# Another order of GpSimd's transfers in the expert stage of a two-block network

### Which function is being tuned?

```python
def hierarchical_moe(hn, rg_w, rg_b, re_w, re_b, w_gate, w_up, w_down):
    """Top-1 expert group, then top-2 gated-MLP experts inside the chosen group."""
    ...
    xs = jnp.take(xt, row_tok, axis=0).reshape(n_blocks, MOE_BLOCK, dm)

    def expert_block(args):
        xb, e = args
        return (jax.nn.silu(xb @ w_gate[e]) * (xb @ w_up[e])) @ w_down[e]

    ys = lax.map(expert_block, (xs, block_e)).reshape(n_rows, dm)
    ys = ys * row_gate[:, None].astype(ys.dtype)
    out = jnp.zeros((n_tok, dm), ys.dtype).at[row_tok].add(ys)
```

### Which lines change?

Within one round of GpSimd's loop, the load of the next up matrices becomes the first issue. The gather and the first adding transfer follow it, then the load of the gate matrices, then the second adding transfer. The load of the down matrices stays last. What each issue waits for, what is moved and the programs of all other engines stay as they were.

```diff
     for s in range(STEPS):
+        if s + 1 < STEPS:
+            pool_load(k, "up", s + 1)
         if s + 2 < STEPS:
             pool_gather(k, s + 2)
         if s > 0:
             pool_scatter(k, s - 1, 0)
-        if s + 1 < STEPS:
-            pool_load(k, "up", s + 1)
+        if s + 2 < STEPS:
+            pool_load(k, "gate", s + 2)
         if s > 0:
             pool_scatter(k, s - 1, 1)
-        if s + 2 < STEPS:
-            pool_load(k, "gate", s + 2)
         if s + 1 < STEPS:
             pool_load(k, "down", s + 1)
```

### What did one profiled run look like?

One profiled execution on the slowest core, in us unless ns is written; L12 is line 12 of the kernel. 1 busy time (PEld: TensorE's weight loads), 2 busy tenths in 40 slices (PEclk: granted clock), 3 DMA queues, 4 the chain that ended last, 5 costly groups with the idle time before them and its releaser, 6 DMA issues.

```text
span 3695.2 us, 42823 instructions
## 1 busy us (share of the span) xinstructions
PE 3592.0 (97%) x17403; PEld 2421.7 (66%) x17403; DVE 1753.5 (47%) x3232; ACT 1060.6 (29%) x1899; POOL 628.6 (17%) x639
## 2 busy tenths in 40 slices
PE   8999899999999999998999999999999997999998
PEld 4666568778888876665678888888764675333333
DVE  3666775455444446766854333333536654000002
ACT  2444333322222224443343222222130421111111
POOL 1121111111111102121111111111010001444443
PEclk9999999999999999999999999999999997999999
DMA  6001551222111140003612111111300124877643
GB/s 222 31 27 32 175 188 52 76 81 86 46 46 46 46 168 26 27 21 117 238 52 69 46 46 46 46 46 47 136 14 2 53 104 194 316 273 255 225 115 114
DMA packets 179057, 364.78 MB, mean 99 GB/s; under 512 B 38992, under 2 KB 108312, under 8 KB 172716
## 3 DMA queue, kind: packets, MB, share of 16 engines
q1 hardware_dynamic: 147484, 238.10, 18.8%
q0 software_dynamic: 29920, 123.28, 10.0%
q10 hardware_dynamic: 1456, 0.66, 0.1%
HBM read 521.86 MB, written 47.71 MB: 154 GB/s over the span
## 4 chain that ended last, share of the span: by engine, by line
PE 89%; DVE 5%; DMA 2%; ACT 1%; issue 1%; POOL 1%; SPq 0%; DVEq 0%; POOLq 0%; ACTq 0%
PE psum L226 70%; PE psum L3822 13%; PE psum L234 4%; DMA arena<-in_w_ada 1%; DVE arena L493 1%; DVE arena L1148 1%; DVE stat L1462 0%; PE psum L2962 0%; DMA weight_ring<-in_expert_w_up,be_i 0%; DMA arena<-in_expert_w_down,be_i 0%; DVE arena L434 0%; DVE arena L1207 0%; POOL stat L269 0%; PE psum L814 0%; PE psum L545 0%
## 5 line engine op out<-in xcount | busy, mean ns | idle before, releaser
L226 PE MATMUL psum<-arena_r,arena_r 128*128 128x512 f32 x4300 | 1365.1, 398 | 1.0 <-POOL weight_ring_r L2024 1.0
L226 PEld LDWEIGHTS psum<-arena_r,arena_r 128*128 128x128 f32 x4300 | 811.1, 189 | 200.5 <-issue 2.1
L226 PE MATMUL psum<-arena 128*128 128x128 f32 (+9 forms) x4026 | 828.0, 382 | 9.9 <-DVE arena L1229 3.8
L226 PEld LDWEIGHTS psum<-arena 128*128 128x128 f32 (+1 forms) x4026 | 505.2, 192 | 288.3 <-issue 195.3
L226 PE MATMUL psum<-arena_r,weight_ring_r 128*128 128x512 f32 x1472 | 527.8, 393 | 0.0
L2067 DVE TENSOR_TENSOR arena<-arena,psum 128x512 f32<-128x512 f32 x512 | 343.2, 686 | 247.5 <-PE psum L226 247.5
L226 PE MATMUL psum<-weight_ring_r,arena_r 128*128 128x512 f32 x1126 | 452.7, 402 | 0.0
L3822 PE MATMUL psum<-arena 128*64 128x512 f32 x1536 | 341.5, 597 | 5.0 <-DMA arena<-in_expert_w_gate,be_i 3.7
L2024 POOL TENSOR_TENSOR weight_ring_r<-weight_ring,arena_r 128x1024 fp32r<-128x1024 f32 x64 | 154.9, 2421 | 1115.8 <-ACT arena_r L1974 1115.8
L226 PEld LDWEIGHTS psum<-arena_r,weight_ring_r 128*128 128x128 f32 x1472 | 275.0, 188 | 64.8 <-issue 1.0
L2058 DVE TENSOR_TENSOR arena_r<-arena,arena_r 128x512 fp32r<-128x512 f32 x128 | 88.6, 692 | 471.1 <-ACT arena_r L2012 471.1
(11 more groups left out here) (426 smaller groups left out, 3375.0 us busy)
## 6 DMA issues: line engine op xcount, KB each, us to landing
arena<-in_w_ada SPq DMA_DIRECT2D x36, 1024.0 KB, 7.9
weight_ring<-in_w_mlp_up SPq DMA_DIRECT2D x32, 1024.0 KB, 5.3
weight_ring<-in_w_mlp_down SPq DMA_DIRECT2D x32, 1024.0 KB, 5.0
arena<-in_w_in SPq DMA_DIRECT2D x6, 2048.0 KB, 19.0
arena<-in_w_out SPq DMA_DIRECT2D x4, 2048.0 KB, 10.4
arena<-tmp_mixed SPq DMA_DIRECT2D x16, 512.0 KB, 3.3
arena<-in_w_ada SPq DMA_DIRECT2D x16, 512.0 KB
tmp_x_res<-arena SPq DMA_DIRECT2D x16, 512.0 KB, 2.7
```

Of the source, the lines that this page charges most:

```text
L226: i = self.nc.tensor.matmul(out, lhs, rhs, start=start and n == 0, stop=stop and n == len(pairs) - 1)
```

### How fast was the old version?

| what | before |
|---|---|
| median of 3 runs | 3696.75 us (3696.49 to 3699.42) |
| the profiled execution's own time | 3696.48 us |
| its span | 3695.2 us |
| expert stage in it, roughly | 3105 to 3670 us |
| PE busy over the whole span | 3592.0 us (97%) |
| PE busy, 3115 to 3200 us of the span; moved | 83.78 of 85 us; 297 GB/s |
| PE busy, 3200 to 3300; moved | 97.45 of 100 us; 302 GB/s |
| PE busy, 3300 to 3400; moved | 100.00 of 100 us; 242 GB/s |
| PE busy, 3500 to 3665; moved | 163.42 of 165 us; 82 GB/s |
| moved, 3260 to 3300 | 15.89 MB, mean 397 GB/s, with the 16 DMA engines busy over 90% of nearly all of it |
| moved by GpSimd's queue, 2850 to 3696 | 119.08 MB |

### Faster or slower?

New time over old: 1.0023, so close to no change.

The changed kernel took 3705.86 us in the median of 20 runs (3700.37 to 3712.26), and the kernel before 3697.52 us in 20 runs beside it (3694.05 to 3700.14). The ratio is 1.0023, with a 95% interval of 1.0017 to 1.0029: slower by 8.3 us, or 0.23%. The profiled execution took 3708.4 us, with a span of 3707.1 us.

A forecast was written before the change was run, and what follows sets the result against it. The prediction took TensorE to bound the expert stage, at 22.66 us of work per block pair. It summed minus 1 us (tight pair) and plus 3 us (other pairs) to about 3699 us, within 0.2%, range 3695 to 3706 us.

The forecast's parts named there:

- The most that the order can give back: Expert stage: TensorE waits 2.5 us for an up matrix and 0.5 us for a down matrix; at most about 3 us.
- The tight pair: Pair with up matrices landing at 3290.5 us: they end an estimated 1 us earlier, transposes follow; no net gain, within 1 us.
- Two or three other pairs that miss by some 2 us each: Pairs replacing two up matrices at once (10.6 us): these and the gather miss by about 2 us; plus 2 to 4 us.
- The load of the down matrices, held by the first adding transfer's landing: GpSimd's down issue: held by a landing that took 10.7 us, but gate matrices ahead keep the queue full; counted as nothing.
- The strongest way to the other side: Six saturated pairs: late gather and late down issue stall TensorE some 2 us in each, giving about 3709 us.
- Slower by over 0.2%: Whole kernel: outcome given 0.14, against 0.83 for within 0.2% and 0.03 for faster by over 0.2%.

### Why was the prediction wrong?

**The main cause.** The change makes the kernel slower by 8.3 us because two transfers that TensorE soon waits for are now issued too late. The first is a round's gather, which TensorE wants at the start of the next round. It goes behind the load of the up matrices, which must wait for the up products; with that alone the kernel took 3701.8 us against 3696.9 of the kernel before. The second is the load of the down matrices. It goes behind the second of a round's two adding transfers (`pool_scatter` in the diff: each adds 64 result rows into a sum in DRAM), which waits for the first one to land, and the first one now stands behind the up matrices in the queue; with the gather back in front and this left, the kernel took 3703.2 us against the same 3696.9. With both undone, and the first adding transfer still behind the up matrices, it took 3698.2 us against 3697.8 of the kernel before. In the tightest stretch, from 3281 to 3319 us, the delays go with a transfer queue left empty just ahead of it (some 8 us in the round before) and within it (4 us). At the other loss, a wait for down matrices at 3195 us, the queue was full, and how the later issue costs time there is not shown.

**The most that the order can give back: about 3 us.** That was right: TensorE waited only 3 us for these matrices before. The 2.5 us wait for an up matrix went away, but a longer one took its place.

**The tight pair, in which TensorE had waited for an up matrix: no net gain, within 1 us.** The prediction took the queue there as backed up, so that a change of order changes only who lands last. The wait there did move from the up matrices to the gathered rows, 2.50 us before and 3.65 us after. But just ahead of it came 1.12 us of waiting for gate matrices that was not in the sum. The step missed the round ahead of this one: there the queue stands empty once the down matrices have landed, and the old order put the gather and the first adding transfer into that pause. The changed kernel moved 5.10 MB in that round, the kernel before 6.11 MB; the 1.0 MB was to be moved in the next, full round, at 415 GB/s, an estimated 2.4 us. The three waits agree with it: 1.12 + 3.65 - 2.50 is 2.3 us. With the gather alone late the round moved 5.62 MB and the same sum of waits is 1.7 us. That the missing bytes are the reason is argued from these rows; no kernel filled the pause with something else.

**Two or three other pairs that miss by some 2 us each: plus 3 us.** Not seen. Past the tight pair the rounds recur every 22.66 us in the changed kernel as they did before. Some 10 us between a gather's issue and its use were enough where the queue wasn't backed up: the gather of the round from 3249 us landed 8.2 us after its issue. This was the only term that made the forecast slower than the kernel before, so that the forecast pointed the right way was luck.

**The load of the down matrices, held by the first adding transfer's landing: nothing, since the gate matrices ahead of it keep the queue full.** This is the step that failed, and the largest error. In the tight round the second adding transfer waited 8.9 us for the first one to land. The gate matrices did not last that long: the queue was all but empty for 4 us, and the down load went out some 7 us after TensorE was done with the old matrices. TensorE then waited 1.54 us. In the earlier round the gate matrices did keep the queue full (402 GB/s from 3165 to 3195 us), and yet a hold of 6.0 us went with a wait for down matrices of 1.90 us, 0.52 us before. With the gather back in front and this hold left in place, the wait for down matrices was 2.64 us in the tight pair and 1.68 us in the earlier one, and the kernel took 3703.2 us. With the hold taken away and the gather left late, no wait for down matrices was over 0.65 us, and it took 3701.1 us. The hold was priced at nothing; alone it cost about 6 us (3703.2 against 3696.9 us, 5.7 us in the trace), and on top of the late gather 4 to 5 us by the traces. Whether the wait does all of this, or in part the second adding transfer's own bytes ahead of the down load, was not tried.

**The slower matmuls behind a wait** were left out of the prediction's sum as well. In the changed kernel the granted clock was 1.00 (2.4 GHz) in the stretch before the wait for gathered rows, and 0.55 in the 3.5 us from the first product behind it, near 1.2 GHz for most of it. Windows view of the changed kernel (stretch, its length, busy time and count by engine, granted clock, transfer share, GB/s):

```profile
3285.00:3295.80 10.80, 10.80 (x52) 3.56 (x50) 0.69 (x1) 0.60 (x1) 3.38 (x3) 1.00 1.00 424
3300.59:3304.10 3.51, 3.51 (x11) 1.17 (x12) 0.00 (x0) 1.74 (x3) 2.47 (x3) 0.55 0.36 35
```

The 32 matmuls behind that wait took 8.78 us, not 7.09, so 1.7 us are added to 3.65. Within the loop the kernel before paid this once, behind its up wait (8.70 us); the changed kernel paid it twice, at 3195 and at 3301 us. The Trainium skill (TensorE: Matmul & The Clock Gate, HAM oscillation) describes matmuls that start cold behind a wait for a transfer; the granted clock of 0.55 behind this wait agrees.

**The range and the other side.** The predicted 3699 us was 6.9 us short; the measured median lies at the upper edge of the range of 3695 to 3706. The strongest way to the other side, a late gather and a late down issue that both stall TensorE, some 2 us in each of six pairs, is what happened, but both only in the tight stretch, with the down wait alone at 3195 us. Slower by over 0.2% was given a chance of 0.14, with the held load counted as nothing; the rows before spoke against that, with a landing of 10.7 us for a small transfer behind a backlog.

### What carries over to other kernels?

On an engine that issues transfers in program order, an issue is as late as the longest wait in front of it; so before moving one, list for each issue the waits that now stand ahead of it, the landings of other transfers among them, and put a price on each. Look for the pauses of the queue just ahead of its fullest stretch: here small transfers that filled such a pause cost nothing that could be seen, and with them moved into the full stretch TensorE stalled. When an experiment defers work to take a wait away, see that the end of the kernel does not pay for it; compare the stage in the trace as well as the total.

### What did the runs show of the hardware that was not expected?

An adding transfer of 64 rows of 4 KB (0.26 MB) took 16 us from issue until the next one could start when it stood behind up matrices in the queue (3284.91 to 3301.02 us), and the next one was issued with no wait for it where the queue was short (3246.27 and 3253.15 us in the kernel before).

A wait of TensorE costs more than its length, but not every time. Behind waits of 1.90, 2.50, 2.64 and 3.65 us the next 32 matmuls took 8.70 to 8.78 us instead of 7.09; behind 1.54 us they took 7.09 us. The length of the wait does not decide it: in the second profile of the changed kernel they took 8.78 us behind 2.02 us, and 7.09 us behind 2.07 us (in a stretch with a granted clock of 1.00). What tells the two apart was not tried.

The time ahead of the loop differs by several microseconds between executions of these kernels, whose programs are the same there: the first transposes of the loop began at 3119.5 to 3128.8 us of the span, and in the two profiles of the changed kernel at 3126.6 and 3128.8. The spread of single runs (3700 to 3712 us for the changed kernel) is larger than the effect; medians of many runs, or the stage alone, are needed to see it.
